# Adaptive scale and shift as per-partition columns, applied after the transpose, in an eight-core decoder step

## The chip, the cores and the metric

The kernel runs on all 8 cores of one Trainium2 chip, one program with different data on each. The time is the device time of the slowest core, in microseconds (us). A verdict compares medians of several executions.

## The reference, cut to what matters

One mixer layer. The change concerns only the first lines: how h is made from x.

```python
def _pre(x, c, norm_g, w_ada, b_ada, w_in):
    mod = jnp.einsum("nd,de->ne", jax.nn.silu(c), w_ada) + b_ada      # w_ada is 1024 x 3072
    shift, scale, gate = jnp.split(mod[:, None, :], 3, axis=-1)
    h = _rmsnorm(x, norm_g) * (1.0 + scale) + shift
    z = jnp.einsum("nld,de->nle", h, w_in)
    return _split_proj(z), gate
```

z is cut into 14 parts (pooling, dilated attention, short convolution, windowed attention), each branch makes its rows, and `x + gate * (y @ w_out)` with a last RMSNorm is stored. There are 2048 prompt rows with one c, and eight sample rows, each with its own c.

## The kernel before, in words

Each core holds 1412 columns of h, transposed (model dimension on partitions): its share of prompt rows, their halo, and a sample row. They are made in 11 tiles, `TILE_ORDER`, most of 128 rows; the tenth in order (`SAMPLE_AT` = 9) has 68 rows: three copies of the sample row, one of the shift, and 64 prompt rows.

The first stage, "values", makes h and multiplies it by the 512 (for the first five tiles 384) columns of w_v. All full-precision products of h are three float32r products of a high and a low part (`three`, lines 658 to 660), 24 instructions a tile (`values`, 707). For tile i: SyncE loads 128 rows of x (`x_load`, 498); ScalarE squares and sums them and takes the root (`square`, 979); VectorE takes the reciprocal and multiplies the rows by it and by the scale in one instruction (`x_norm`, `times_scale`, 1241); TensorE transposes them in 8 pieces into PSUM (`x_turn`, 694, line 704); ScalarE rounds PSUM to the high part (`high_part`, 990); VectorE subtracts it (`low_part`, 1250); then TensorE multiplies, ScalarE copies the result out (`evac`, 1021, line 1029), and POOL stores it (`v_store`).

The scale comes from w_ada, read in 12 blocks of 1 MB (128 partitions x 4 x 512 floats), two for each 512 columns of mod: scale first, then shift, then gate (`ADA_ORDER`). In `strips` (662, line 675) the silu of c is the stationary operand, 32 columns wide, and the 512 columns of w_ada move past it; four strips of PSUM hold partial sums. VectorE adds the bias (`part`, 1203). `spread` (679) sums the strips with a column of ones and copies the row to all 128 partitions; `scale_chunk` (1210) makes (1 + scale) g of it for the prompt. `sample_row` (687) and `sample_rows` (1215) do it for the sample row, `add_shift` (1226) adds the shift to its rows. The prompt's shift goes through the products as one column of h and is added to the results.

w_v arrives in four blocks of 512 KB in the two buffers `w_raw`, is rounded by ScalarE (`raw_high`, 995, line 1019), and its low part is made by VectorE for two blocks and by POOL for two (line 579).

The order of every engine is written by hand. SyncE issues all these loads from one queue, in order, so that a wait ahead of one load holds all behind it: c, two blocks of w_ada, bias, constants, two blocks of w_v, a block of w_ada, g (512 KB), x 0, a block of w_ada, two of w_v, x 1 to 5, and then line 535's list. There are two buffers for w_ada and four for x. `x_load` i waits until tile i - 4 is transposed, `ada_load` n until block n - 2 is multiplied. ScalarE runs, for each i, high_part(i), then the squares of tiles ahead (from i = 3 on square(i + 4)), then evac(i - 1). TensorE runs values(i), x_turn(i + 2), and `strips` after values 1, 3, 6 and 8.

After the 11 tiles the projections (`project`, 751) read h 26 times against w_in, and attention and the output projection follow. These stages aren't edited, but for the counts of their waits.

Of the kernel before, what the change touches and what calls it, by code (L numbers as in the profile page):

```python
# [137 lines left out]
def build_program(nc, a):  # L138

    with ExitStack() as ctx:  # L140
# [49 lines left out]
        ada = [Plan(ring_at + 8192 * b).put(f"ada{b}", [P, 4, 512]) for b in range(2)]  # L190

# [6 lines left out]
        s_bc = st.put("s_bc", [P, D])  # L198
        shift_rows = st.put("shift_rows", [4, D])
        mod = st.put("mod", [P, 3 * D])  # L200
        g_bc = st.put("g_bc", [P, D])
        c_silu = st.put("c_silu", [P, KD, 32])
        c_sb = Plan(ha_at).put("c_sb", [P, KD, 2])
# [93 lines left out]
        ada_loaded = [sem(f"ada_loaded{b}") for b in range(2)]  # L297
        x_loaded = [sem(f"x_loaded{b}") for b in range(4)]
        raw_loaded = [sem(f"raw_loaded{b}") for b in range(2)]
        zeroed = sem("zeroed")  # L300
# [9 lines left out]
        scale_ready = sem("scale_ready")  # L310
# [6 lines left out]
        x_shifted = sem("x_shifted")  # L317
# [156 lines left out]
        ADA_ORDER = (2, 3, 0, 1, 4, 5)  # L474

        def mod_chunk(j):
            c = 512 * ADA_ORDER[j]
            return mod[:, c:c + 512]

# [11 lines left out]
        def _(sp):  # L491
            def ada_load(n):
                j, r = ADA_ORDER[n // 2], n % 2
                if n >= 2:
                    sp.wait_ge(strip_half, n - 1)
                sp.dma_start(ada[n % 2][:], wv[:, 4 * r:4 * r + 4, 512 * j:512 * j + 512]).then_inc(ada_loaded[n % 2], 16)

            def x_load(i):
                c0, rows = TILES[TILE_ORDER[i]]
                if i >= 4:  # L500
                    sp.wait_ge(xt_done, i - 3)
                sp.dma_start(x_in[i % 4][0:rows, :], a["x_rows"][c0:c0 + rows, :]).then_inc(x_loaded[i % 4], 16)

            def raw_load(r):
                if 2 <= r < 4 + NT + 2:
# [4 lines left out]
                if r < 4:  # L510
                    sp.dma_start(w_raw[r % 2][:].rearrange("p (k c) -> p k c", k=2), a["w_v"][:, 2 * r:2 * r + 2, :]).then_inc(
                        raw_loaded[r % 2], 16)
                elif r < 4 + NT:
                    sp.dma_start(w_raw[r % 2][:], a["w_tiles"][r - 4]).then_inc(raw_loaded[r % 2], 16)
                else:
                    sp.dma_start(w_raw[r % 2][:], a["w_out"][r - 4 - NT]).then_inc(raw_loaded[r % 2], 16)
# [5 lines left out]
            sp.dma_start(mod[0:2, :], a["b_ada"]).then_inc(mod_loaded, 16)  # L522
            sp.dma_start(consts[:, 0:C_EARLY], a["const"][:, 0:C_EARLY]).then_inc(const_loaded, 16)
            raw_load(0)
            raw_load(1)
            ada_load(2)
            sp.dma_start(g_bc[:], a["norm_g"]).then_inc(mod_loaded, 16)
            x_load(0)
            ada_load(3)
            raw_load(2)  # L530
            raw_load(3)
            for i in range(1, 6):
# [31 lines left out]
        def _(pool):  # L564
# [11 lines left out]
            for r in range(2, 4):  # L576
                pool.wait_ge(raw_hi, r + 1)
                k = slice(2 * r, 2 * r + 2)
                nc.gpsimd.tensor_tensor(wv_lo[:, k, :], w_raw[r % 2][:].rearrange("p (k c) -> p k c", k=2),
# [4 lines left out]
            pool.wait_ge(row_done, 6)  # L584
# [57 lines left out]
            for k in range(Y):  # L642
                r = 4 + NT + k
                pool.wait_ge(raw_loaded[r % 2], 16 * (r // 2 + 1))
# [11 lines left out]
        def _(pe):  # L656
# [4 lines left out]

            def strips(j):

                b = 4 + j if j < 2 else 6
                if j == 2:
                    pe.wait_ge(scale_ready, 2)
                if j == 4:
                    pe.wait_ge(row_copied, 4)
                if j > 2:
                    pe.wait_ge(part_ready, j)  # L670
                for r in range(2):
                    n = 2 * j + r
                    pe.wait_ge(ada_loaded[n % 2], 16 * (n // 2 + 1))
                    for c in range(4):
                        m = pe.matmul(psum[32 * c:32 * c + 32, b, :], c_silu[:, 4 * r + c, :], ada[n % 2][:, c, :],  # L675
# [3 lines left out]
            def spread(j):  # L679

                pe.wait_ge(part_ready, j + 1)
                if j == 5:
                    pe.wait_ge(gate_ready, 1)
                pe.matmul(bank(6 + j if j < 2 else 7), consts[:, C_SELP:C_SELP + 1].broadcast_to([P, P]), mod_chunk(j),
                          start=True, stop=True).then_inc(bc_done, 1)

            def sample_row(n, j, rows):

                if n >= 2:
                    pe.wait_ge(row_copied, n - 1)  # L690
                pe.matmul(psum[0:rows, 6 + j % 2, :], consts[:, C_SELS:C_SELS + rows], mod_chunk(j),  # L691
                          start=True, stop=True).then_inc(row_done, 1)

            def x_turn(i):
                rows = TILES[TILE_ORDER[i]][1]
                if i == SAMPLE_AT:
                    pe.wait_ge(x_shifted, 1)
                else:
                    pe.wait_ge(x_scaled, i + 1)
                if i >= 2:  # L700
                    pe.wait_ge(h_ready, i - 1)
                dst = turned(i, rows)
                for k in range(KD):
                    m = pe.transpose(dst[:, k, :], x_in[i % 4][0:rows, k * P:k * P + P], ident[0:rows, 0:rows])  # L704
                m.then_inc(xt_done, 1)

            def values(i):
# [6 lines left out]
                if i == 0:  # L714
                    split_done(pe, 1)
                    split_done(pe, 3)
                hi, lo = h_cols(1, c0, c0 + rows), h_cols(0, c0, c0 + rows)
                for k in range(KD):
                    m = three(psum[0:rows, i % 2, 0:w], hi[:, k, :], lo[:, k, :], wv_hi[:, k, 0:w], wv_lo[:, k, 0:w],
                              k == 0, k == KD - 1)  # L720
                m.then_inc(group_done, 1)

            pe.wait_ge(c_ready, 1)
            strips(0)
            pe.wait_ge(const_loaded, 16)
            spread(0)
            strips(1)
            spread(1)
            x_turn(0)
            x_turn(1)  # L730
            for i in range(11):
# [3 lines left out]
                if i in (1, 3, 6, 8):  # L735
                    strips({1: 2, 3: 3, 6: 4, 8: 5}[i])
                if i == 4:
                    pe.wait_ge(part_ready, 4)
                    for j in range(4):
                        sample_row(j, j, 68 if j < 2 else 4)  # L740
# [220 lines left out]
            for t in range(NT):  # L961
                project(t)
                if t == 0:
                    spread_shift()
                    for j in range(4, 6):
                        sample_row(j, j, 1)
# [11 lines left out]
        def _(act):  # L978
            def square(i):
                rows = TILES[TILE_ORDER[i]][1]  # L980
                act.wait_ge(x_loaded[i % 4], 16 * (i // 4 + 1))
                if i:
                    act.wait_ge(sumsq, i)
                nc.scalar.activation(junk_x[0:rows, :], x_in[i % 4][0:rows, :], ACT.Square,  # L984
# [5 lines left out]
            def high_part(i):  # L990
                c0, rows = TILES[TILE_ORDER[i]]
                act.wait_ge(xt_done, i + 1)
                nc.scalar.copy(h_cols(1, c0, c0 + rows), turned(i, rows)).then_inc(hi_ready, 1)
# [756 lines left out]
```

## Time and profile before

| | |
|---|---|
| median of 3 runs | 411.03 us |
| the three runs | 411.03, 412.83, 407.69 us |
| span of the profiled execution, slowest core (3) | 408.5 us |
| spans of the eight cores | 396.2 to 408.5 us |
| TensorE busy, slowest core | 358.5 us (88%) |
| VectorE, ScalarE, POOL busy | 179.8, 141.0, 94.1 us |
| moved from and to HBM by that core | 47.97 and 4.57 MB |

The profiled execution has no time beside its span; the span is from the first to the last instruction of the slowest core. In the rows, PE is TensorE's matmul, PEld its weight load, DVE VectorE, ACT ScalarE, POOL GpSimd, SPq SyncE's queue. A float32 matmul is two instructions in the rows, a float32r one or a transpose is one.

### The profile page before, as it was taken

Reading aid. Unit: us, or ns where it says so; the run is one execution under the profiler, and the core shown is the slowest. Engines: PE = TensorE matmul, PEld = TensorE weight load, DVE = VectorE, ACT = ScalarE, POOL = GpSimd, SP = SyncE. Lnnn points to the kernel's source line nnn. Section 1 sums busy time; section 2 is a strip of 40 time slices with the busy share of each in tenths; the row PEclk is TensorE's granted clock in tenths of the full one; section 3 lists DMA queues with packets and bytes.
Section 4 is the critical chain, followed back from the end, with each engine's and each line's share of the span. In section 5 each row is a group of like instructions: output and inputs, shape, how many; then the busy total and the mean of one; then the engine's idle time right before and its main releaser. Section 6 shows DMA issues by size and latency. Waiting matters only on the chain.

```text
span 408.5 us, 5849 instructions; the slowest of 8 cores (396.2 to 408.5 us)
## 1 busy us (share of the span) xinstructions
PE 358.5 (88%) x2372; PEld 300.4 (74%) x2372; DVE 179.8 (44%) x324; ACT 141.0 (35%) x249; POOL 94.1 (23%) x66
## 2 busy tenths in 40 slices
PE   1156989999999999999896959989999798989993
PEld 0005977577589799999895859779888687877682
DVE  2146543722211414023567535564464667571434
ACT  1226552241220322133331154225457457460132
POOL 0005010010010200070796000100219557760000
PEclk9999999999999999998796989999999689566998
DMA  7994898719820422079326933462011311500002
GB/s 205 263 284 185 247 288 220 246 52 285 327 93 0 126 114 99 5 197 321 110 100 73 171 124 133 77 110 97 2 53 53 104 53 53 207 2 0 0 2 103
DMA packets 18371, 52.91 MB, mean 130 GB/s; under 512 B 2711, under 2 KB 3000, under 8 KB 18214
## 3 DMA queue, kind: packets, MB, share of 16 engines
q1 hardware_dynamic: 15544, 43.88, 36.7%
q0 software_dynamic: 2800, 8.65, 7.8%
q8 instruction: 19, 0.31, 0.4%
q14 instruction: 8, 0.07, 0.0%
HBM read 47.97 MB, written 4.57 MB: 129 GB/s over the span
## 4 chain that ended last, share of the span: by engine, by line
PE 68%; DMA 19%; DVE 8%; issue 2%; ACT 2%; SPq 0%; DVEq 0%; ACTq 0%
PE psum L658 15%; PE psum L659 14%; PE psum L660 14%; DMA ada<-w_ada 8%; DMA w_raw<-w_tiles 6%; PE psum L803 5%; PE psum L842 5%; PE psum L817 4%; DMA g_bc<-norm_g 3%; DMA x_in<-x_rows 2%; PE psum L675 2%; DVE w_lo L1275 1%; PE psum L704 1%; PE psum L691 1%; DVE lg L1444 1%
## 5 line engine op out<-in xcount | busy, mean ns | idle before, releaser
L658 PE MATMUL psum<-h_hi_b,w_hi 128*128 128x260 f32 (+3 forms) x288 | 89.0, 309 | 10.1 <-DVE z_c L1365 4.6
L659 PE MATMUL psum<-h_lo_b,w_hi 128*128 128x260 f32 (+3 forms) x288 | 88.1, 306 | 0.0
L660 PE MATMUL psum<-h_hi_b,w_lo 128*128 128x260 f32 (+3 forms) x288 | 87.8, 305 | 0.0
L658 PEld LDWEIGHTS psum<-h_hi_b,w_hi 128*128 128x128 f32 x288 | 58.1, 202 | 12.3 <-DVE w_lo L1275 6.8
L659 PEld LDWEIGHTS psum<-h_lo_b,w_hi 128*128 128x128 f32 x288 | 58.4, 203 | 0.0
L660 PEld LDWEIGHTS psum<-h_hi_b,w_lo 128*128 128x128 f32 x288 | 58.3, 202 | 0.0
L1275 DVE TENSOR_TENSOR w_lo<-w_raw,w_hi 128x1024 fp32r<-128x1024 f32 x26 | 34.1, 1314 | 49.2 <-ACT w_hi L1019 46.2
L1019 ACT CAST w_hi<-w_raw 128x1024 fp32r<-128x1024 f32 x26 | 27.1, 1047 | 37.5 <-DMA w_raw<-w_tiles 19.6
L650 POOL TENSOR_SCALAR w_raw<-w_raw,y_t 128x1024 f32<-128x1024 f32 x8 | 24.4, 3051 | 30.5 <-DVE wo L1285 30.5
L675 PE MATMUL psum<-ada,c_silu 128*32 128x512 f32 x96 | 15.8, 754 | 11.8 <-DMA ada<-w_ada 11.8
L571 POOL DMA_DIRECT2D v_dram<-v_stage x11 | 6.2, 566 | 76.7 <-ACT v_stage L1029 76.7
L842 PE MATMUL psum<-v,p_t 128*128 128x64 f32 x168 | 21.6, 284 | 2.5 <-DVE o_nat L1462 2.5
L842 PEld LDWEIGHTS psum<-v,p_t 128*128 128x128 f32 x168 | 21.2, 204 | 2.7 <-issue 2.7
L1462 DVE TENSOR_SCALAR o_nat<-psum,stats 128x64 f32<-128x64 f32 x20 | 5.7, 284 | 38.1 <-PE psum L837 22.9
L1118 ACT COPY p_t<-psum 128x1024 f32<-128x1024 f32 x12 | 12.1, 1012 | 26.3 <-PE psum L817 26.3
L984 ACT ACTIVATE gate_bc<-x_in 128x1024 f32<-128x1024 f32 (+1 forms) x11 | 11.6, 1059 | 26.5 <-DMA x_in<-x_rows 26.5
L616 POOL TENSOR_TENSOR v<-v,vb 128x1920 f32<-128x1920 f32 (+2 forms) x3 | 17.3, 5781 | 15.2 <-DMA dec_vn<-v_dram 15.2
L817 PE MATMUL psum<-consts,lg 128*128 128x128 f32 (+1 forms) x128 | 20.3, 302 | 0.0
L658 PE MATMUL psum<-wv_hi,h_hi_b 128*128 128x512 f32 (+1 forms) x48 | 20.1, 419 | 0.0
L1103 ACT ACTIVATE lg<-lg,stats 128x1024 f32<-128x1024 f32 (+1 forms) x20 | 19.0, 951 | 1.7 <-DVE stats L1444 1.7
L653 POOL TENSOR_TENSOR s_acc<-s_acc,w_raw 128x1024 f32<-128x1024 f32 x8 | 18.8, 2356 | 0.7
L659 PE MATMUL psum<-wv_lo,h_hi_b 128*128 128x512 f32 (+1 forms) x48 | 19.0, 395 | 0.0
(237 smaller groups left out, 672.4 us busy)
## 6 DMA issues: line engine op xcount, KB each, us to landing
w_raw<-w_tiles SPq DMA_DIRECT2D x26, 512.0 KB, 4.9
ada<-w_ada SPq DMA_DIRECT2D x12, 1024.0 KB, 10.3
x_in<-x_rows SPq DMA_DIRECT2D x10, 512.0 KB, 8.5
w_raw<-w_out SPq DMA_DIRECT2D x9, 512.0 KB, 3.4
w_raw<-w_v SPq DMA_DIRECT2D x4, 512.0 KB, 11.4
consts<-const SPq DMA_DIRECT2D x1, 1947.0 KB, 14.1
v<-v_dram POOLq DMA_DIRECT2D x4, 384.0 KB, 7.9
v<-v_dram POOLq DMA_DIRECT2D x1, 1536.0 KB, 14.0
```

Of the source, the lines that this page charges most:

```text
L650: nc.gpsimd.tensor_scalar(w_raw[r % 2][:], w_raw[r % 2][:], y, None, ALU.mult).then_inc(ys_weighed, 1)
L653: nc.gpsimd.tensor_tensor(s_acc[:], s_acc[:], w_raw[r % 2][:], ALU.add).then_inc(ys_added, 1)
L658: pe.matmul(out, hi, mhi, start=start, stop=False)
L659: pe.matmul(out, hi, mlo, start=False, stop=False)
L660: return pe.matmul(out, lo, mhi, start=False, stop=stop)
L675: m = pe.matmul(psum[32 * c:32 * c + 32, b, :], c_silu[:, 4 * r + c, :], ada[n % 2][:, c, :], start=(r == 0), stop=(r == 1))
L803: m = pe.matmul(psum[r0:r1, b, at:at + k_.shape[-1]], q_, k_, start=True, stop=True)
L817: m = pe.transpose(psum[0:w, 4 + x // 512, x % 512:x % 512 + P], lg[s % 3][:, x:x + w], ident)
L842: pe.matmul(out, pt[:, P * x:P * x + P], v, start=(x == 0), stop=False)
L1019: nc.scalar.copy(dst, raw).then_inc(raw_hi, 1)
L1103: nc.scalar.activation(lg[s % 3][:, 0:u.width], lg[s % 3][:, 0:u.width], ACT.Exp, scale=-1.0, bias=stats[:, c:c + 1], accum_out=stats[:, c ...
L1275: dve.tensor_tensor(dst, raw, hi.bitcast(F32), ALU.subtract).then_inc(raw_split, 1)
```

## The change: what it does

- x rows are multiplied by their reciprocal root alone (`unit_rows`), transposed, and the PSUM result is multiplied by the scale, now a column for each partition and k, into a float32 tile `hf` in SBUF (it reuses the x buffer; `full_part`). `high_part` and `low_part` read `hf`. The sample's columns get scale and shift there.
- The eight columns of scale and eight of shift (for prompt and sample at once) come from `mod_columns`: 128 x 128 blocks of w_ada are the stationary operand, and the two columns of silu(c) move, 32 matmuls a call. Four calls replace `strips` 0 to 3, `spread` 0 and 1 and the first four `sample_row`. The gate's strips stay.
- g and the bias of scale and shift are loaded as 24 rows of 128 and transposed once; g's 512 KB are gone.
- Four buffers for w_ada instead of two, five for x instead of four, four separate ones for w_v.
- The orders of SyncE, TensorE, ScalarE and VectorE are rewritten.

```diff
             def ada_load(n):
-                if n >= 2:
-                    sp.wait_ge(strip_half, n - 1)
+                if 4 <= n < 8:
+                    sp.wait_ge(mod_mm, n // 2 - 1)
+                elif n in (8, 9):
+                    sp.wait_ge(mod_mm, 4)
+                elif n >= 10:
+                    sp.wait_ge(strip_half, n - 9)
             def x_load(i):
-                if i >= 4:
-                    sp.wait_ge(xt_done, i - 3)
+                if i >= 5:
+                    sp.wait_ge(h_ready, i - 4)
...
+            sp.dma_start(consts[:, 0:C_EARLY], a["const"][:, 0:C_EARLY]).then_inc(const_loaded, 16)
+            x_load(0)
+            sp.dma_start(mod_rows[0:8, :], ...)
+            sp.dma_start(mod_rows[8:24, :], ...)
             ada_load(0)
             ada_load(1)
+            x_load(1)
+            ada_load(2)
+            ada_load(3)
+            for r in range(4):
+                wv_load(r)
             sp.wait_ge(zeroed, 2)
+            sp.dma_start(mod[0:2, :], a["b_ada"][:, 2 * D:3 * D]).then_inc(mod_loaded, 16)
+            for i in range(2, 5):
                 x_load(i)
-            for what, n in ((ada_load, 4), (ada_load, 5), (x_load, 6), (x_load, 7), (ada_load, 6), (ada_load, 7), (x_load, 8),
-                            (x_load, 9), (ada_load, 8), (ada_load, 9), (x_load, 10), (ada_load, 10), (ada_load, 11)):
+            for what, n in ((ada_load, 4), (ada_load, 5), (x_load, 5), (ada_load, 6), (ada_load, 7), (x_load, 6), (x_load, 7),
+                            (ada_load, 8), (ada_load, 9), (x_load, 8), (ada_load, 10), (x_load, 9), (ada_load, 11), (x_load, 10)):
...
+            def mod_columns(m):
+                for r in range(2):
+                    ada_ready(pe, 2 * m + r)
+                for c in range(4):
+                    at = 2 * (4 * m + c)
+                    for k in range(KD):
+                        mm = pe.matmul(psum[:, 6, at:at + 2], ada[ADA_BUF[2 * m + k // 4]][:, k % 4, P * c:P * c + P],
+                                       c_silu[:, k, 0:2], start=(k == 0), stop=(k == KD - 1))
+                mm.then_inc(mod_mm, 1)
             def x_turn(i):
+                pe.wait_ge(x_scaled, i + 1)
                 if i >= 2:
-                    pe.wait_ge(h_ready, i - 1)
+                    pe.wait_ge(hf_ready, i - 1)
...
-            strips(0)
-            spread(0)
-            strips(1)
-            spread(1)
-            x_turn(0)
+            x_turn(0)
+            mod_columns(0)
             x_turn(1)
+            mod_columns(1)
             for i in range(11):
                 values(i)
                 if i + 2 < 11:
                     x_turn(i + 2)
-                if i in (1, 3, 6, 8):
-                    strips({1: 2, 3: 3, 6: 4, 8: 5}[i])
-                if i == 4:
-                    for j in range(4):
-                        sample_row(j, j, 68 if j < 2 else 4)
+                if i in (2, 4):
+                    mod_columns(2 if i == 2 else 3)
+                if i in (6, 8):
+                    strips(4 if i == 6 else 5)
                 if i in (7, 9):
                     spread(4 if i == 7 else 5)
...
             for i in range(11):                       # ScalarE
                 high_part(i)
-                for m in {0: (2,), 1: (3, 4), 2: (5, 6)}.get(i, (i + 4,)):
-                    if m < 11:
-                        square(m)
+                if i == 0:
+                    for r in range(1, 4):
+                        raw_high(r)
+                    square(2)
+                if i + 3 < 11:
+                    square(i + 3)
                 if i:
                     evac(i - 1)
...
+            def full_part(i):
+                dve.wait_ge(xt_done, i + 1)
+                x, h = turned(i, rows), hf(i)
+                if i != SAMPLE_AT:
+                    dve.tensor_tensor(h, x, scale(1, rows), ALU.mult).then_inc(hf_ready, 1)
...
+            unit_rows(0)
+            unit_rows(1)
+            scale_columns()
             for i in range(11):
+                full_part(i)
+                if i == 0:
+                    raw_low(0)
                 low_part(i)
+                if i == 0:
+                    raw_low(1)
+                if i + 2 < 11:
+                    unit_rows(i + 2)
+                if i in (7, 9):
+                    part(4 if i == 7 else 5)
+                if i == 5:
+                    shift_columns()
```

## Rows read from the trace of the kernel before

**Rows 1.** Spans and mean granted clock of the slowest and the fastest core.

```profile
core 3: 408.5 us, clock 0.925
core 7: 396.2 us, clock 0.942
```

**Rows 2.** Chain of waits of core 3, two loads: start, length, what.

```profile
40.57 12.79 DMA ada<-w_ada
...
54.53 11.58 DMA ada<-w_ada
```

**Rows 3.** Stretches: busy us (count) by engine, PEclk, DMA share, GB/s; core 3, then core 7.

```profile
20.00:30.00 10.00, 5.84 (x18) 0.91 (x18) 3.56 (x6) 2.73 (x4) 0.00 (x0) 1.00 0.97 283
...
40.00:60.00 20.00, 20.00 (x131) 18.27 (x130) 9.34 (x11) 9.25 (x18) 1.85 (x3) 1.00 0.92 314
...
100.00:120.00 20.00, 20.00 (x106) 14.93 (x99) 5.20 (x8) 4.67 (x6) 2.05 (x4) 1.00 0.41 143
```

**Rows 4.** Timeline of TensorE, core 3: start, length, line, [idle before, its cause].

```profile
11.43 1.93 PE L675 MATMUL psum<-ada,c_silu 128*32 128x512 f32 x8 [1.47 <-DMA ada<-w_ada]
...
27.87 1.93 PE L675 MATMUL psum<-ada,c_silu 128*32 128x512 f32 x8 [0.81 <-DMA ada<-w_ada]
...
34.43 1.97 PE L704 MATMUL psum<-consts,x_in 128*128 128x128 f32 x8 [1.74 <-DVE x_in L1241]
...
39.34 0.67 PE L658 MATMUL psum<-wv_hi,h_hi_a 128*128 128x384 f32 x1
...
46.04 0.42 PE L658 MATMUL psum<-wv_hi,h_hi_a 128*128 128x384 f32 x1
...
50.32 1.04 PE L704 MATMUL psum<-consts,x_in 128*128 128x128 f32 x8
```

**Rows 5.** Chain of waits of core 3, the small steps among the tiles.

```profile
72.46 3.53 PE psum L691 x8
...
97.19 0.91 PE psum L684 x2
...
103.67 0.87 PE psum L704 x8
104.54 1.85 PE psum L675 x16
```

**Rows 6.** Timeline of ScalarE, core 3.

```profile
45.45 0.48 ACT L1029 COPY v_stage<-psum 128x384 f32<-128x384 f32 x1 [1.97 <-PE psum L660]
...
57.76 1.06 ACT L984 ACTIVATE gate_bc<-x_in 128x1024 f32<-128x1024 f32 x1 [0.54 <-DMA x_in<-x_rows]
...
67.90 1.06 ACT L984 ACTIVATE gate_bc<-x_in 128x1024 f32<-128x1024 f32 x1 [7.12 <-DMA x_in<-x_rows]
...
69.28 0.46 ACT L1029 COPY v_stage<-psum 128x384 f32<-128x384 f32 x1
69.64 1.02 ACT L993 CAST h_hi_b<-psum 128x1024 fp32r<-128x1024 f32 x1
...
118.57 0.59 ACT L1029 COPY v_stage<-psum 128x512 f32<-128x512 f32 x1 [4.03 <-PE psum L660]
```

**Rows 7.** Timeline of core 3: VectorE's low part of h, POOL's of w_v.

```profile
70.69 1.23 DVE L1253 TENSOR_TENSOR h_lo_b<-psum,h_hi_b 128x1024 fp32r<-128x1024 f32 x1 [1.32 <-ACT h_hi_b L993]
...
31.48 5.11 POOL L579 TENSOR_TENSOR wv_lo<-w_raw,wv_hi 128x1024 fp32r<-128x1024 f32 x2 [31.04 <-ACT wv_hi L1019]
```

**Rows 8.** The tile of w_ada's blocks: its twelve 1 MB loads, issue to landing.

```profile
DMA to landing us min/median/max: 6.7/10.3/14.4
```

**Rows 9.** Chain of waits, core 3: fourteen instructions with 128x128 weights and 64 moving columns.

```profile
300.89 1.51 PE psum L842 x14
...
319.96 3.22 PE psum L842 x14
```

**Rows 10.** Stretches of core 3: 320 to 322 (columns as in 3), and line 895 alone (TensorE, weight load, clock, DMA).

```profile
320.00:322.00 2.00, 2.00 (x10) 2.00 (x10) 0.00 (x0) 1.71 (x3) 1.92 (x2) 0.50 0.00 0
...
272.40:273.20 0.80, 0.69 (x6) 0.69 (x6) 1.00 0.88 323
```

More of the change, by code:

```diff
@@ L190, in build_program @@
         ada = [Plan(ring_at + 8192 * b).put(f"ada{b}", [P, 4, 512]) for b in range(2)]
+        wv_far = [Plan(hb_at + 4096 * b).put(f"wv_far{b}", [P, D]) for b in range(2)]
         st = Plan(rest_at)
@@ L197, in build_program @@
         x_in = [st.put(f"x_in{b}", [P, D]) for b in range(4)]
[L198 to L201, printed above, removed]
+        ada += [st.put(f"ada{b}", [P, 4, 512]) for b in range(2, 4)]
+        x_in.append(st.put("x_in4", [P, D]))
+        mod = st.put("mod", [P, D])
         c_silu = st.put("c_silu", [P, KD, 32])
+        mod_rows = st.put("mod_rows", [24, P])
+        mod_cols = st.put("mod_cols", [P, 24])
+        s_col = st.put("s_col", [P, KD, 2])
+        shift_col = st.put("shift_col", [P, KD, 2])
         c_sb = Plan(ha_at).put("c_sb", [P, KD, 2])
@@ L474, in build_program, with ada_ready, hf @@
         ADA_ORDER = (2, 3, 0, 1, 4, 5)
+        ADA_BUF = (0, 1, 2, 3, 0, 1, 2, 3, 2, 3, 2, 3)
+        def ada_ready(eng, n):
+            eng.wait_ge(ada_loaded[ADA_BUF[n]], 16 * ADA_BUF[:n + 1].count(ADA_BUF[n]))
         def mod_chunk(j):
-            c = 512 * ADA_ORDER[j]
+            c = 512 * (j - 4)
             return mod[:, c:c + 512]
+        def hf(i):
+            rows = TILES[TILE_ORDER[i]][1]
+            return x_in[i % 5][:, 0:KD * rows].rearrange("p (k t) -> p k t", t=rows)
         def half(j):
@@ L1072, in _ @@
             act.wait_ge(const_loaded, 16)
+            square(0)
+            square(1)
             raw_high(0)
[L1074 to L1078 removed]
             for i in range(11):
                 high_part(i)
[L1081 to L1083 removed]
+                if i == 0:
[4 more added lines that the diff above has]
+                    square(i + 3)
                 if i:
@@ L1203, in part, with pairs, both, scale_columns @@
             def part(j):
-                dve.wait_ge(strip_half, 2 * j + 2)
-                if j == 0:
-                    dve.wait_ge(mod_loaded, 32)
-                dve.tensor_tensor(mod_chunk(j), mod_chunk(j), bank(4 + j if j < 2 else 6), ALU.add).then_inc(part_ready, 1)
-            def scale_chunk(j):
-                dve.wait_ge(bc_done, j + 1)
-                dve.scalar_tensor_tensor(s_bc[:, half(j)], bank(6 + j), 1.0, g_bc[:, half(j)], ALU.add, ALU.mult).then_inc(
-                    scale_ready, 1)
-            def sample_rows():
-                for j in range(4):
-                    dve.wait_ge(row_done, j + 1)
-                    if j < 2:
-                        g = g_bc[0:68, half(j)]
-                        m = dve.scalar_tensor_tensor(g, psum[0:68, 6 + j % 2, :], 1.0, g, ALU.add, ALU.mult)
-                    else:
-                        m = dve.tensor_copy(shift_rows[:, half(j)], psum[0:4, 6 + j % 2, :])
-                    m.then_inc(row_copied, 1)
-            def add_shift():
-                dve.wait_ge(x_scaled, SAMPLE_AT + 1)
-                x = x_in[SAMPLE_AT % 4][0:4, :]
-                dve.tensor_tensor(x, x, shift_rows[:], ALU.add).then_inc(x_shifted, 1)
-            def root_inverse(i):
+                dve.wait_ge(strip_half, 2 * j - 6)
+                if j == 4:
+                    dve.wait_ge(mod_loaded, 16)
+                dve.tensor_tensor(mod_chunk(j), mod_chunk(j), bank(6), ALU.add).then_inc(part_ready, 1)
+            def pairs(at):
+                return psum[:, 6, at:at + 16].rearrange("p (k n) -> p k n", n=2)
+            def both(c):
+                return mod_cols[:, c:c + KD].unsqueeze(2).broadcast_to([P, KD, 2])
+            def scale_columns():
+                dve.wait_ge(mod_mm, 2)
+                link(dve.tensor_tensor(s_col[:], pairs(0), both(16), ALU.add))
+                link(dve.scalar_tensor_tensor(s_col[:], s_col[:], 1.0, both(0), ALU.add, ALU.mult))
+            def shift_columns():
+                dve.wait_ge(mod_mm, 4)
+                dve.tensor_tensor(shift_col[:], pairs(16), both(8), ALU.add).then_inc(part_ready, 1)
+                dve.wait_ge(part_ready, 1)
+            def unit_rows(i):
                 rows = TILES[TILE_ORDER[i]][1]
```

173 lines of the change are left out of this document (70 added, 103 removed).

## The prediction, on record before the changed kernel ran

> **What bounds the kernel now.** I read the spans of the cores first, then the chain of waits, stretches by time, and the timelines of the first stage, because nothing behind it is edited. The cores end within 12 us of each other [rows 1]. On core 3, the slowest, the chain passes through loads of w_ada up to 66 us [rows 2], and the DMA moves 283 GB/s at a share of 0.97 [rows 3]: the first 66 us are loads and TensorE together. From there it is TensorE. On core 7 TensorE is busy 20.00 of 20 us in each of the four stretches from 40 to 120 us, first and last shown [rows 3]. The copy-out of the last of the 11 tiles, the end of this stage, starts at 118.57 us on core 3 [rows 6]. So time added to TensorE there, or holes between its tiles, arrives at the end one for one; the 289.9 us behind it are taken as they are. The profiled span of 408.5 us lies 2.5 us under the median, 411.03; I add 2.5 to each span. Two per cent (8 us) is about what a measurement tells from no change.
>
> **The price of one `mod_columns`.** It is 32 float32 matmuls, 64 instructions, each with 128 columns of weights and 2 moving ones. No row has that. The nearest: fourteen instructions with the same weights and 64 moving columns take 1.51 us, 0.108 each, and, at another place, 3.22 us, 0.230 each [rows 9]; the granted clock there is 0.50, the lower level of 1.2 GHz [rows 10]. With 1 moving column and weights of 6 rows by 128 columns, six instructions take 0.69 us, 0.115 each [rows 10], so few moving columns save nothing, the weight load sets the pace. One call is then 64 x 0.108 = 6.9 us at the upper level and 64 x 0.230 = 14.7 us at the lower; `strips`, which it replaces, took 1.85 us [rows 5].
>
> Which level? In 320 to 322 us TensorE is busy 2.00 of 2 us in matmul and in weight load and still holds 0.50 [rows 10]. The work there is the 64-column one. With 2 columns the array does less still. So I take the lower level for the two calls ahead of the tiles, which start after idle time, and for the two among the tiles, which start at the upper level, the middle, (6.9 + 14.7) / 2 = 10.8 us, with both ends kept.
>
> The Trainium skill says otherwise (TensorE: Matmul & The Clock Gate, "The HAM clock gate"): the clock is released by how busy the engine has been, and weight loads without a gap would be busy. By that each call would be near 6.9 us; this is the second rival. The row at 320 us speaks against it.
>
> **The head, up to the first product.** Before, the second block of w_ada was there at 11.43 us and the fourth at 27.87 [rows 4]. Now 0.1 MB of constants and 0.5 MB of x go ahead of the first; at 0.26 to 0.28 MB/us [rows 3] that is some 2.5 us more, and half a us for issues: 14.5. The fourth has g and two blocks of w_v (1.5 MB) fewer ahead and x 1 (0.5) more: 3.4 to 4 earlier, 24.5. Then: first call 14.5 + 14.7 = 29.2; x_turn(1), cold as in the row, 1.97 [rows 4], 31.2; second call 14.7, 45.9. Behind it: two small instructions for the scale, 0.5; full_part 1.2, as a 1024-wide VectorE instruction from PSUM takes [rows 7]; high_part 1.05, low_part 1.23 [rows 6, 7]: 49.9 for the first product, against 39.34 [rows 4]. That is +10.6; at the upper level it would be 35.4, -3.9.
>
> **Tile 0.** ScalarE now runs raw_high(1) to (3) behind high_part(0), 1.05 each, and POOL's two parts of 2.55 each [rows 7] come behind those: the last block of w_v is ready 6.1 us after the first product, then six instructions of 24. So 7.1 us, to 57.0. Before it was 45.3 - 39.34 = 6.0 [rows 4, 6] against 4.3 for a later one of that width (46.04 to 50.32 [rows 4]); a start at the lower level costs 1.6.
>
> **Up to the fourth call.** x_turn(2), (3), (4) at 0.95 and values 1 and 2 at 4.3: 11.45, to 68.5. mod_columns(2) 10.8: 79.3. Values 3 after a slow start 5.9, x_turn 0.95, values 4 4.3, x_turn 0.95: 91.4. mod_columns(3) 10.8: call its end M = 102.2. Loads up to x 7 (3.5 MB behind x 4) are long there.
>
> **Two holes behind it.** SyncE issues w_ada 8 and 9 only when the fourth call has ended, and x 8 stands behind them. ScalarE runs high_part(5), square(8), evac(4), high_part(6): square(8) waits for x 8, and what values(6) needs stands behind it. The same three loads (two blocks, one x) took 67.90 - 57.76 = 10.1 us before, from one x landed to the next [rows 6]; with the issue, M + 10.7. From there square and root 1.38, evac 0.36 (67.90, 69.28, 69.64 [rows 6]), high 1.05, low 1.23 [rows 7], 4.0 in all: values(6) starts at M + 14.7. TensorE was free at M + 8.1 (values(5) 5.6 + 1.6 for the slow start, x_turn 0.9). Hole: 6.6. In the old order x 8 went ahead of blocks 8 and 9, and ScalarE's wait of 7.12 us [rows 6] lay under two tiles.
>
> The second is its repeat. w_ada 10 waits for the first half of strips(4), which follows values(6), and x 9 stands behind it; square(9) holds high_part(7). values(6), a slow start again, 7.2; x_turn 0.9; half of strips 0.95: M + 23.8. A 1 MB block lands no sooner than 6.7 us after its issue [rows 8], x 9 (0.27 MB) 0.9 later: M + 31.4. Then 4.1: values(7) at M + 35.5, where TensorE was free at M + 24.7. Hole: 10.8. The third in this row, x 10, has most of values(7) as cover, and costs nothing; without the cover it would be up to 4.
>
> The rest: values(7) 7.2, x_turn 0.5, spread 0.9 [rows 5], values(8) 5.6 (a 512-wide tile: 98.1 to 103.67 [rows 5]), x_turn 0.9, strips 1.9, values(9) 5.6, spread 0.9, values(10) 5.6: M + 64.6 = 166.8. Gone are four sample_rows, 3.53 [rows 5], and four strips, which is in this sum since it counts only what is left.
>
> **At nothing.** VectorE has unit_rows (about 1), full_part 1.2, low_part 1.2 a tile, 3.4 us beside 5 to 6 of TensorE; before 2.6. If the cover goes, as behind the holes, it is in the 4.0. g's 0.5 MB, the five x and four w_ada buffers shorten loads that no longer bound. Past the stage w_in's blocks and late constants are issued some 40 us ahead of its end: no wait is added.
>
> **Sum.** 166.8 - 118.6 = +48.2; span 408.5 + 48.2 = 456.7, time **459 us**.
>
> **The rivals.**
> 1. The calls among the tiles keep the upper level (weights still warm from the tiles). Each is 6.9, -3.9 twice, and no slow start in values(3), -1.6: 450. For it: the 1.51 us row, with wide work around it. Against: 2 columns are far fewer than 64.
> 2. The upper level from the first call on (after a short start at the lower). The head ends at 35.4, -14.5, and rival 1's -9.4: 435. Against it the 320 us row.
> 3. The lower level, but the holes don't open, if the loads land under values(5) and (6): -6.6 - 10.8 - 3.2 for the two slow starts: 438. It would need 2.5 MB in some 4 us, against 10.1 in the row.
> 4. Not slower: TensorE is the sole bound and never leaves the upper level, since weight loads keep it busy and the loads run ahead. Head 35.4, tile 0 to 42.5, the rest 11.45 + 6.9 + 10.5 + 6.9 gives M = 78.3, and 42.4 behind it without holes: 120.7, +2.1, so 413. It decides when a call costs under 7 us and x 8 lands within M + 2.5. For it: the loads of the head start sooner, core 7 has no holes today. Against: the order of ScalarE.
>
> **How the numbers follow.** The forecast 0.45; rival 1 0.20; rival 2 0.15; rival 3 0.10; rival 4 0.05; still less than rival 4, by cheaper weight loads than any row of 128 columns shows, 0.02; 0.03 above. The two ends of a call among the tiles move 459 by 7.8 each way, 451 to 467. I give 430 to 468, which leaves out rival 4 and the tails. Faster 0.02 (what is under rival 4), within 2% (to 419) 0.05, slower 0.93.
>
> **What would show it.** In the timeline of TensorE 64 instructions on w_ada, some 14.7 us twice ahead of the first product, about 10.8 twice later, granted clock 0.50 in the stretches; first product near 50; ScalarE's squares of tiles 8 and 9 with waits for x of many us, and TensorE idle 6 to 11 us ahead of values(6) and (7); the last copy-out near 167. The forecast is wrong if a call takes 7 us at the granted clock 1.00, or if TensorE goes from values(5) to (7) without idle time. Should the stages behind take other than some 290 us on the slowest core, the sum fails there.

## The result, and the profile after

The changed kernel takes 464.62 us (median of 4 runs, 461.98 to 468.25); the kernel before 410.26 us (4 runs, 407.69 to 412.83). The ratio is 1.131, 95% interval 1.122 to 1.141: slower. The forecast was 459 us, range 430 to 468. In some executions some cores of one die have a lower granted clock than the others; the ratios leave those executions out, and where too few others were left, none is given.

The spans and clocks of the slowest and the fastest core, to be held against [rows 1], and from the page the busy times of the slowest, core 2:

```profile
core 2: 460.2 us, clock 0.909
...
core 4: 444.8 us, clock 0.914
```

```profile
PE 388.3 (84%) x2553; PEld 344.8 (75%) x2553; DVE 181.5 (39%) x330; ACT 141.3 (31%) x249; POOL 93.7 (20%) x66
...
L695 PE MATMUL psum<-c_silu,ada 128*128 128x2 f32 x256 | 47.3, 322 | 1.0 <-DMA ada<-w_ada 1.0
L684 PE MATMUL psum<-wv_hi,h_hi_b 128*128 128x512 f32 (+1 forms) x48 | 22.1, 460 | 25.5 <-DVE h_lo_b L1285 25.5
```

Those two groups are 72.8 us, more than the loss; the strips, the sample rows and some waits of the head, which are gone, stand against them. The four calls of `mod_columns` keep TensorE 47.3 us, and the products of the 512-wide tiles wait 25.5 us for the low part of h (18.3 to 25.5 on the eight cores, 21.5 in the mean). All other engines were busy about as long as before.

TensorE's timeline, against [rows 4]: start, length, and in brackets the idle time ahead and its cause.

```profile
14.25 13.78 PE L695 MATMUL psum<-c_silu,ada 128*128 128x2 f32 x64 [0.96 <-DMA ada<-w_ada]
...
29.63 13.65 PE L695 MATMUL psum<-c_silu,ada 128*128 128x2 f32 x64
47.35 0.69 PE L684 MATMUL psum<-wv_hi,h_hi_a 128*128 128x384 f32 x1 [4.07 <-DVE h_lo_a L1285]
...
65.64 10.74 PE L695 MATMUL psum<-c_silu,ada 128*128 128x2 f32 x64
...
87.73 9.09 PE L695 MATMUL psum<-c_silu,ada 128*128 128x2 f32 x64
...
113.75 0.80 PE L684 MATMUL psum<-wv_hi,h_hi_b 128*128 128x512 f32 x1 [9.06 <-DVE h_lo_b L1285]
...
140.09 0.79 PE L684 MATMUL psum<-wv_hi,h_hi_b 128*128 128x512 f32 x1 [16.47 <-DVE h_lo_b L1285]
```

The first product starts at 47.35 us; the two holes are ahead of values(6) and values(7). Their cause isn't VectorE, which only stands last in the row: ScalarE's timeline, against [rows 6], shows it.

```profile
109.45 1.06 ACT L1010 ACTIVATE gate_bc<-x_in 128x1024 f32<-128x1024 f32 x1 [24.27 <-DMA x_in<-x_rows]
...
111.02 0.48 ACT L1058 COPY v_stage<-psum 128x384 f32<-128x384 f32 x1
111.39 1.05 ACT L1019 CAST h_hi_b<-x_in 128x1024 fp32r<-128x1024 f32 x1
...
135.89 1.06 ACT L1010 ACTIVATE gate_bc<-x_in 68x1024 f32<-68x1024 f32 x1 [23.45 <-DMA x_in<-x_rows]
...
169.55 0.59 ACT L1058 COPY v_stage<-psum 128x512 f32<-128x512 f32 x1 [4.04 <-PE psum L686]
```

ScalarE waits 24.27 us for x 8 and 23.45 for x 9; the rounding of the tile that TensorE wants next (L1019) stands behind. The last copy-out starts at 169.55 us, 51.0 later than in [rows 6]. From there to the end it is 460.2 - 169.5 = 290.7 us, before 289.9. So the whole loss, 51.7 us of span, lies in the edited stage. The cores differ by up to 12.5 us there; the mean of the eight last copy-outs is 167.6 us, before 116.2, and 51.4 later.

SyncE's queue shows why x came so late, and the stretches (columns as in [rows 3]) what the DMA did meanwhile:

```profile
96.85 0.93 SPq L517 DMA_DIRECT2D ada<-w_ada  x2
97.82 0.50 SPq L524 DMA_DIRECT2D x_in<-x_rows  x1
122.82 0.37 SPq L517 DMA_DIRECT2D ada<-w_ada  x1
123.23 0.41 SPq L524 DMA_DIRECT2D x_in<-x_rows  x1
123.68 0.37 SPq L517 DMA_DIRECT2D ada<-w_ada  x1
124.09 1.98 SPq L524 DMA_DIRECT2D x_in<-x_rows  x1
126.12 1.21 SPq L541 DMA_DIRECT2D w_raw<-w_tiles  x2
```

```profile
122.00:126.00 4.00, 1.62 (x16) 0.26 (x8) 0.00 (x0) 0.00 (x0) 0.00 (x0) 1.00 0.13 33
126.00:130.00 4.00, 0.00 (x0) 0.00 (x0) 0.00 (x0) 0.00 (x0) 0.00 (x0) 0.61 0.89 239
130.00:136.00 6.00, 0.00 (x0) 0.00 (x0) 0.00 (x0) 0.11 (x1) 0.00 (x0) 0.50 1.00 265
```

The two blocks are issued at the end of the fourth call (87.73 + 9.09 = 96.82), and x 8 behind them. x 9 is issued at 123.23 and ScalarE has it at 135.89, 12.7 us later.

Last, the clock inside the second half of the first call and inside the third, core 2:

```profile
20.00:24.00 4.00, 4.00 (x20) 4.00 (x21) 0.00 (x0) 0.00 (x0) 0.00 (x0) 1.00 1.03 250
...
66.00:68.00 2.00, 2.00 (x20) 2.00 (x20) 1.06 (x1) 0.90 (x1) 0.28 (x1) 1.00 0.26 98
68.00:70.00 2.00, 2.00 (x15) 2.00 (x15) 1.79 (x3) 1.49 (x4) 0.00 (x0) 0.71 0.00 0
70.00:72.00 2.00, 2.00 (x11) 2.00 (x11) 0.27 (x1) 0.00 (x0) 0.00 (x0) 0.50 0.00 0
```

In the third call matmul and weight load are both busy 2.00 of 2 us throughout, with the same instruction all the time; the granted clock goes from 1.00 to 0.50, that is from 2.4 to 1.2 GHz, and the rate from 20 to 11 instructions in 2 us. In the first two calls the row of the clock reads 1.00 as well, but 20 instructions in 4 us are the pace that goes with 0.50 later. There the length of the calls tells the level, not the row.

### The profile page after: what moved, and what is told of

The parts are those of the page before. It is cut to its first block, busy times and chain, and to the rows that moved or that the text cites. A ratio compares the mean times of both kernels' runs of the same rounds, so it can differ in the third digit from the quotient of the medians.

```text
span 460.2 us, 6220 instructions; the slowest of 8 cores (444.8 to 460.2 us)
## 1 busy us (share of the span) xinstructions
PE 388.3 (84%) x2553; PEld 344.8 (75%) x2553; DVE 181.5 (39%) x330; ACT 141.3 (31%) x249; POOL 93.7 (20%) x66
## 4 chain that ended last, share of the span: by engine, by line
PE 67%; DMA 14%; DVE 9%; ACT 4%; issue 3%; POOL 1%; SPq 1%; DVEq 0%; ACTq 0%
PE psum L684 13%; PE psum L685 12%; PE psum L686 12%; PE psum L695 10%; DMA w_raw<-w_tiles 7%; DMA x_in<-x_rows 5%; PE psum L829 4%; PE psum L868 4%; PE psum L843 3%; DVE w_lo L1307 3%; DMA ada<-w_ada 2%; PE psum L733 2%; ACT w_hi L1048 1%; DVE lg L1470 1%; POOL wv_lo L605 1%
## 5 line engine op out<-in xcount | busy, mean ns | idle before, releaser
L684 PE MATMUL psum<-h_hi_b,w_hi 128*128 128x260 f32 (+3 forms) x288 | 88.2, 306 | 12.6 <-ACT gates L1089 5.3
L685 PEld LDWEIGHTS psum<-h_lo_b,w_hi 128*128 128x128 f32 x288 | 56.9, 197 | 0.0
L686 PEld LDWEIGHTS psum<-h_hi_b,w_lo 128*128 128x128 f32 x288 | 56.8, 197 | 0.0
L1307 DVE TENSOR_TENSOR w_lo<-w_raw,w_hi 128x1024 fp32r<-128x1024 f32 x26 | 35.6, 1372 | 49.2 <-ACT w_hi L1048 48.4
L695 PEld LDWEIGHTS psum<-c_silu,ada 128*128 128x128 f32 x256 | 47.4, 292 | 1.3 <-issue 1.3
L695 PE MATMUL psum<-c_silu,ada 128*128 128x2 f32 x256 | 47.3, 322 | 1.0 <-DMA ada<-w_ada 1.0
L684 PE MATMUL psum<-wv_hi,h_hi_b 128*128 128x512 f32 (+1 forms) x48 | 22.1, 460 | 25.5 <-DVE h_lo_b L1285 25.5
L684 PEld LDWEIGHTS psum<-wv_hi,h_hi_b 128*128 128x128 f32 (+1 forms) x48 | 10.0, 207 | 30.6 <-DVE h_lo_b L1285 26.7
L1010 ACT ACTIVATE gate_bc<-x_in 128x1024 f32<-128x1024 f32 (+1 forms) x11 | 11.6, 1055 | 58.5 <-DMA x_in<-x_rows 58.5
L1285 DVE TENSOR_TENSOR h_lo_b<-x_in,h_hi_b 128x1024 fp32r<-128x1024 f32 (+1 forms) x6 | 6.9, 1142 | 42.1 <-ACT h_hi_b L1019 42.1
L685 PE MATMUL psum<-wv_lo,h_hi_b 128*128 128x512 f32 (+1 forms) x48 | 20.6, 429 | 0.0
L686 PE MATMUL psum<-wv_hi,h_lo_b 128*128 128x512 f32 (+1 forms) x48 | 20.4, 425 | 0.0
L642 POOL TENSOR_TENSOR v<-v,vb 128x1920 f32<-128x1920 f32 (+2 forms) x3 | 16.5, 5525 | 16.9 <-DMA dec_vn<-v_dram 16.9
## 6 DMA issues: line engine op xcount, KB each, us to landing
ada<-w_ada SPq DMA_DIRECT2D x12, 1024.0 KB, 10.5
```

Source lines behind the costliest of these rows:

```text
L642: nc.gpsimd.tensor_tensor(t, t, vb[:, c].unsqueeze(1).broadcast_to([P, n, c.stop - c.start]), ALU.add).then_inc(v_shifted, 1)
L684: pe.matmul(out, hi, mhi, start=start, stop=False)
L685: pe.matmul(out, hi, mlo, start=False, stop=False)
L686: return pe.matmul(out, lo, mhi, start=False, stop=stop)
L695: mm = pe.matmul(psum[:, 6, at:at + 2], ada[ADA_BUF[2 * m + k // 4]][:, k % 4, P * c:P * c + P], c_silu[:, k, 0:2], start=(k == 0), stop=( ...
L1307: dve.tensor_tensor(dst, raw, hi.bitcast(F32), ALU.subtract).then_inc(raw_split, 1)
```

## The experiments

The theory behind the forecast had two prices, by its rivals 2 and 3 24 and 21 us: TensorE is at its lower clock level in the calls though it never pauses in them, since few columns move (the clock), and SyncE's order holds x 8 and x 9 behind w_ada, which opens two holes (the order). The rivals: the clock doesn't depend on the columns (the 128 x 128 weight loads or what stood ahead set it), or VectorE's and ScalarE's longer work for each tile is what is late (the chain). The letters in an expectation are those it gives itself.

**1. x 8 and x 9 ahead of the blocks of w_ada.**

```diff
-(ada_load, 8), (ada_load, 9), (x_load, 8), (ada_load, 10), (x_load, 9), (ada_load, 11), (x_load, 10)
+(x_load, 8), (x_load, 9), (ada_load, 8), (ada_load, 9), (x_load, 10), (ada_load, 10), (ada_load, 11)
```

> The changed kernel with one edit: x 8 and x 9 are issued ahead of blocks 8 and 9 of w_ada, x 10 ahead of block 10. Theory A (the order is what opens the two holes ahead of values(6) and values(7), 25.5 us in the profile, with a slow start of 1.6 us behind each): both holes go, and the two blocks land under two tiles; 464.6 - 25.5 - 3.2 = 436, TensorE idle under 2 us ahead of each of the two tiles. Theory B (the loads themselves are too much for that stretch, whatever their order): the same bytes are waited for at the strips, so the holes move there and the time stays above 450. Theory C (the multiply behind the transpose keeps VectorE late): little change, above 458.

436.63 us (434.45 to 439.73), ratio to the kernel before 1.070 (1.062 to 1.079), so 28.0 us less than the changed kernel. From the waits of TensorE (us in all, times, longest) and its timeline, core 5:

```profile
PE psum L684 <- DVE h_lo_a L1285: 4.1, 1, 4.1
PE psum L733 <- DVE x_in L1265: 3.1, 1, 3.1
```

```profile
65.97 11.11 PE L695 MATMUL psum<-c_silu,ada 128*128 128x2 f32 x64
...
89.63 10.90 PE L695 MATMUL psum<-c_silu,ada 128*128 128x2 f32 x64
```

The waits for h_lo_b are gone, 21.5 us in the mean of the cores, and with them two slow starts behind idle time, 1.6 us each by the prediction; the mean last copy-out is at 142.6 us, 25.0 sooner. The calls are as dear as before. That shows the order's part and its size: seven loads in another order, 28 us. It also speaks against the chain, since nothing was taken from VectorE.

**2. The other way to the same cure:** ScalarE squares tile i + 2 instead of i + 3, so that the rounding TensorE waits for stands ahead of the square that waits for x. SyncE's order stays.

```diff
-                    square(2)
-                if i + 3 < 11:
-                    square(i + 3)
+                if i + 2 < 11:
+                    square(i + 2)
```

> The changed kernel with ScalarE's squares one tile later: square(i + 2) behind high_part(i) in place of square(i + 3); SyncE's order as changed. Theory A: high_part(6) and (7) no longer stand behind the waits for x 8 and x 9. x 8 arrives as values(6) ends, x 9 some 9 to 13 us behind the half of strips(4), so only x_turn(9) is held, 5 to 8 us, and the two holes of 25.5 us shrink to one of that size; 444 to 449. Theory B (loads too slow in any order): both holes stay, above 458. Theory C (VectorE late): no change, above 460.

449.65 us (447.72 to 452.9), ratio 1.105 (1.091 to 1.119), just above the range expected: 15.0 us back of the 28. The mean last copy-out is at 155.0 us, 12.6 sooner. Core 5, waits and ScalarE's timeline:

```profile
PE psum L733 <- DVE x_in L1264: 11.9, 3, 6.7
...
PE psum L684 <- DVE h_lo_b L1284: 1.1, 1, 1.1
```

```profile
131.03 1.06 ACT L1010 ACTIVATE gate_bc<-x_in 68x1024 f32<-68x1024 f32 x1 [12.46 <-DMA x_in<-x_rows]
```

x still comes late, but the tiles already transposed go ahead; what is left of the holes moved to the transpose of the late tile (L733). The cause is the late load; behind it ScalarE's order doubled the cost.

**3. 128 moving columns instead of 2.** The two columns of silu(c) are followed by 126 of zeros, the results stay the same, and they fill two banks of PSUM. 64 times as many columns move.

```diff
-mm = pe.matmul(psum[:, 6, at:at + 2], ada[...][:, k % 4, P * c:P * c + P], c_silu[:, k, 0:2], ...)
+mm = pe.matmul(psum[:, 6 + m % 2, P * c:P * c + P], ada[...][:, k % 4, P * c:P * c + P], c_wide[:, k, :], ...)
```

> The changed kernel, but each matmul of mod_columns moves 128 columns, the two of silu(c) and 126 zeros, into two banks of PSUM; weights, counts and results are the same. At the lower clock 128 columns cost what the weight load costs, so by itself it saves nothing. Theory A1 (too few moving columns keep TensorE's clock at the lower level): the clock rises, the calls take about 9, 7.3, 7.3 and 7.3 us in place of 13.8, 13.7, 10.7 and 9.1, the first product comes 11 us sooner, one slow start goes; 464.6 - 11.5 - 5.2 - 1.6 = 446. Theory A2 (the clock follows how long the engine has been busy, or the calls are slow for another reason, such as the reads of w_ada's blocks): the calls keep their lengths, 464 within 2.

441.48 us (439.07 to 442.66), ratio 1.084 (1.075 to 1.093): 23.1 us less for more work. TensorE's timeline of core 3, a stretch in the first call and one in the fourth, and the waits:

```profile
14.93 9.14 PE L695 MATMUL psum<-consts,ada 128*128 128x128 f32 x64 [1.04 <-DMA ada<-w_ada]
...
24.79 7.31 PE L695 MATMUL psum<-consts,ada 128*128 128x128 f32 x64
...
71.71 7.31 PE L695 MATMUL psum<-consts,ada 128*128 128x128 f32 x64
```

```profile
20.00:24.00 4.00, 4.00 (x38) 4.00 (x37) 0.00 (x0) 0.00 (x0) 0.00 (x0) 1.00 0.96 357
...
72.00:74.00 2.00, 2.00 (x20) 2.00 (x20) 0.00 (x0) 0.00 (x0) 0.00 (x0) 1.00 0.00 0
```

```profile
PE psum L685 <- DVE h_lo_b L1286: 25.5, 2, 15.3
```

The clock's part is shown: same weights, same count, same place, and in the third and fourth call the granted clock stays 1.00. In the first call 38 instructions run in the 4 us that held 20. No run stands between 2 and 128 columns. The calls took 13.78, 13.65, 10.74 and 9.09 us, together 47.3; now 9.14 and three times 7.31, together 31.1, which is 16.2 less. The mean last copy-out is at 149.5 us, 18.1 sooner: the calls and the slow starts behind two of them. That is what was expected, 18.3; the time gained more, 23.1. In the mean of four executions each, the slowest core of the changed kernel lay 8.8 us above the mean of the eight spans, here 5.4; this is 3.4 us of the difference, the rest is open. The added columns cost nothing: at the upper level 20 instructions run in 2 us with 2 columns (66 to 68 us, above) as with 128 (0.114 us each over a call); with 2 at the lower it is 0.213. TensorE's weight load is busy all the time in both. The holes are untouched: the two parts are separate.

Here the Trainium skill (TensorE: Matmul & The Clock Gate, "LDWEIGHTS (loading the stationary operand)") has the time of the load go with the columns of the weights; by its formula an estimate for 128 is 107 ns. The 0.114 us at the upper level is near it, the 0.213 at the lower is twice that. The rule of the Trainium skill that the prediction weighed (TensorE: Matmul & The Clock Gate, "The HAM clock gate") puts the level down to how busy the engine has been. It doesn't hold in this kernel: TensorE was busy 2.00 of 2 us, and the clock fell.

**4. The multiplication by the scale done twice** for each full tile (1.22 us more on VectorE; the same result is written twice).

```diff
+                    link(dve.tensor_tensor(h, x, scale(1, rows), ALU.mult))
```

> The changed kernel with the multiply behind the transpose (full_part) made twice for each prompt tile, with the same result: 1.2 us of VectorE more a tile, ten times. Theory A (that instruction is hidden among the tiles and on the path only ahead of the first product): +1.2 to +3, 466 to 468. Theory C (VectorE is late in each tile): up to +12, 474 to 477.

463.13 us (461.04 to 464.06), ratio 1.136 (1.126 to 1.147): in time no different from the changed kernel, and under the 466 to 468 expected. TensorE's waits on core 7:

```profile
PE psum L684 <- DVE h_lo_b L1286: 23.6, 2, 15.4
...
PE psum L684 <- DVE h_lo_a L1286: 5.9, 3, 5.3
```

The mean last copy-out is at 172.0 us, 4.4 later. The doubled instruction shows where there is no cover: the wait for h_lo_a ahead of the first product is 5.3 us instead of 4.1, and it stands once behind each hole; three times 1.22 are 3.7 us. Under the other tiles TensorE doesn't wait for it. A cost in every full tile would be three times that. So the chain falls as a cause, and the step "at nothing" stands for the covered tiles; the 4.4 us didn't show in the time.

**5. Both cures together** (1 and 3).

> The changed kernel with both edits at once: x 8 and x 9 ahead of blocks 8 and 9 of w_ada, and 128 moving columns in mod_columns. Theory A (two separate causes, TensorE the bound between them): the gains add, 28 us of the order and 20 to 23 of the clock, 464.6 - 28 - 21 = 415. Theory B (with shorter calls the loads become the bound): TensorE waits for blocks of w_ada or for x, and the time is 422 or more.

419.11 us (413.36 to 421.84) beside 409.04 for the kernel before, ratio 1.024 (1.013 to 1.036): whether it is more than 2% slower isn't shown. It lies between the 415 and the 422 of the two theories. Core 3, one stretch of the former holes and the last copy-out:

```profile
79.00:99.00 20.00, 20.00 (x108) 15.38 (x107) 9.84 (x13) 6.99 (x11) 1.08 (x2) 1.00 0.61 180
```

```profile
122.32 0.59 ACT L1058 COPY v_stage<-psum 128x512 f32<-128x512 f32 x1 [4.03 <-PE psum L687]
```

TensorE has no hole and holds the upper level: what the prediction's fourth rival described. It gave 120.7 us for this last copy-out; it was 120.3 to 122.8 on the eight cores. By the medians the two cures take back 45.5 us of 54.4, less than 28.0 and 23.1 added up; by the mean last copy-out they take back 46.1 of 51.4, more than 25.0 and 18.1 added up. So the two gains add in the stage; why the time falls short is open. In five of these six executions two or more cores had a granted clock of 0.90 or less. The mean, 121.5, is 5.3 us later than before. What stays is TensorE's own work. From the first product to the last copy-out it is 85.2 us in the mean, before 77.9; two calls of 7.31 us in place of two strips of 1.85 and the sample rows' 3.53 [rows 5] make 7.4.

**6. The same columns without loading w_ada as weights.** The four calls are replaced: w_ada moves past the silu of c again (`strips`, 16 instructions of 512 columns), VectorE copies the four strips to SBUF, and four float32 matmuls per 512 columns, with a selecting matrix that moves, sum the strips and turn them into columns at once. SyncE's order is that of run 1.

```diff
-            for k in range(KD):
-                mm = pe.matmul(psum[:, 6, at:at + 2], ada[...][:, k % 4, P * c:P * c + P], c_silu[:, k, 0:2], ...)
+            mm = pe.matmul(psum[:, 7, at:at + 2], strip_sums[:, m % 2, P * c:P * c + P],
+                           consts[:, C_SELS + 2:C_SELS + 4], start=True, stop=True)
```

> The changed kernel with the loads' order of the run above, and with the columns made in another way: the strips of the kernel before (silu(c) stationary, 512 columns of w_ada moving, 1.9 us for a block pair) also for scale and shift, a copy of the strips by VectorE, and 4 matmuls a pair with the strips stationary and 2 selecting columns, which sum the strips and turn them at once (8 instructions in place of 64). The scale is still applied behind the transpose. Theory A (the price of the change is the 64 weight loads a call, and the columns as such cost nothing): the first product near 35, 74 us from there to the end of the stage, 4 to 8 us under the kernel before; 403 to 407. Theory C (scaling behind the transpose, or the new order of the engines, costs by itself): 412 or more, with VectorE or ScalarE as the releaser of the values' matmuls.

407.23 us (8 runs, 403.82 to 408.61) beside 409.04 (11 runs, 403.48 to 416.78) for the kernel before: 1.8 us less, where 4 to 8 were expected. Core 1:

```profile
19.86 1.70 PE L691 MATMUL psum<-consts 128*128 128x2 f32 x8
...
31.07 0.69 PE L682 MATMUL psum<-wv_hi,h_hi_a 128*128 128x384 f32 x1 [4.08 <-DVE h_lo_a L1290]
...
51.41 0.95 PE L691 MATMUL psum<-consts 128*128 128x2 f32 x8
```

```profile
107.87 0.59 ACT L1056 COPY v_stage<-psum 128x512 f32<-128x512 f32 x1 [4.03 <-PE psum L684]
```

The last copy-out starts at 106.8 to 108.4 us on the eight cores, before at 113.6 to 118.6; the means are 107.7 and 116.2. Of these 8.5 us the first product has 7.5: it starts at 30.9 us in the mean, before at 38.3. So nearly all of the gain is made in the head, where g's load is gone and the loads and their buffers are ordered anew. From there to the last copy-out it is 76.8 us instead of 77.9. What scale as a column is worth by itself no run shows.

**7. The same, with all four blocks of w_v split ahead of tile 0.**

```diff
-            raw_high(0)
+            for r in range(4):
+                raw_high(r)
```

> As the run before, and w_v is split ahead of the first tile: ScalarE rounds all four blocks before high_part(0), VectorE makes its two low parts before the scale's columns. Theory A: tile 0 no longer waits for POOL's 5.1 us, which stood 0.8 us on the path beside a slow start, and high_part(0) waits for no more than the last block of w_v, there by 31 us; 1 to 2 us less than the run before, 402 to 405. If w_v's last block lands after 33 us, the same or up to 2 us more.

407.03 us (405.01 to 410.0), no gain; the last copy-outs are at 109.7 to 112.3, in the mean 3.3 us later than in run 6. The 1 to 2 us expected of it didn't come. TensorE's waits on core 0:

```profile
PE psum L682 <- DVE h_lo_a L1289: 5.3, 1, 5.3
PE psum L691 <- DVE consts L1249: 3.7, 1, 3.7
```

On run 6 the same two were 4.1 and 0.8: what was moved ahead of tile 0 holds up tile 0, and the 0.8 us on wv_lo that it removed were less.

**8. Kernel 6 once more, on a second chip** (runs 5 to 7 were on the first, runs 1 to 4 on this one).

> The kernel of e6_select_sp unchanged, on other chips perhaps. In it the last copy-out of the stage started at 106.8 to 108.4 us on all cores, 6 to 10 us sooner than in the kernel before, while its time was 407.2 against 409.0 us. If the rest of the kernel costs as much as in the kernel before, the time is 402 to 405 us, 5 to 8 us under the kernel before. If an earlier stage is given back in the rest (the granted clock of one die was lower there), it is 407 to 409 us again, within 1% of the kernel before.

408.82 us (12 runs, 401.89 to 410.53) beside 412.15 (17 runs, 406.11 to 428.22). The stage again ends sooner (105.9 to 110.6 us, mean 108.5). So by medians over all executions it is 1.8 and 3.3 us under the kernel before, where its first stage ends 8.5 and 7.7 us sooner than in the profile of that kernel. Where the cores' granted clock was over 0.90 the gain arrives: median span 392.9 (44 cores) against 400.8 (80) on the first chip, 395.3 (72) against 401.7 (110) on the second. But in 19 of its 20 executions on the two chips at least two cores stood at 0.90 or less, and one of these ended last; of the kernel before it was 13 of 28. Of kernel 5 it was 5 of 6, of kernel 7 8 of 8. Why is open: no run was made for it. Kernel 6 is thus well faster than the changed kernel, and not shown faster than the kernel before by its median.

## Why the prediction was right, and which of its terms were off

Both halves of the mechanism came out as forecast: slow calls, and two holes made by the order of the loads. One of its readings had less under it than the prediction took it to have, and some terms were right by luck or mis-sized. Its terms:

| step | predicted | measured, core 2 |
|---|---|---|
| second block of w_ada there | 14.5 | 14.25 |
| calls 1 and 2 | 14.7 each | 13.78, 13.65 |
| first product | 49.9 | 47.35 |
| tile 0 | 7.1 | 7.3 |
| call 3 | 10.8 | 10.74 |
| call 4, its end M | 10.8, 102.2 | 9.09, 96.8 |
| x 8 there; hole | M + 10.7; 6.6 | M + 12.6; 9.06 |
| x 9 there; hole | M + 31.4; 10.8 | M + 39.1; 16.47 |
| last copy-out | 166.8 | 169.5 |
| behind it | 289.9 | 290.7 |

- **The level of the clock** came out as forecast, in part by luck. It was read from one row of other work [rows 10]. Those fourteen instructions stand behind 2.50 us of idle time, and the same fourteen without a gap ahead had run at the upper level:

```profile
300.73 1.67 PE L842 MATMUL psum<-v,p_t 128*128 128x64 f32 x14
...
319.96 3.22 PE L842 MATMUL psum<-v,p_t 128*128 128x64 f32 x14 [2.50 <-DVE o_nat L1462]
```

So the long row may as well show a slow start after idle time. It didn't bear the step to few columns as the cause; run 3 does. Rival 1, the upper level in the calls among the tiles, is excluded by the stretches at 0.50. Rival 2 is excluded by the lengths of the first two calls. The 0.50 that the prediction named as a sign doesn't stand in the rows of these two, which read 1.00.
- **The price at the lower level** was a little too dear: 0.230 us per instruction came from 64 moving columns, with 2 it is 0.213. That is 1.0 us for each of the first two calls, and most of the 2.5 us at the first product.
- **The middle for the calls among the tiles** (10.8) meets the third call of core 2, 10.74, by luck. On the eight cores the third and the fourth take 8.6 to 11.2 us, in the mean 9.8 and 9.3. The shape is right, as the call begins at the upper level and ends at the lower, but in the mean it kept the upper level for more than half of its instructions (half at each level would be 10.5).
- **The first hole** missed by 2.5 us on core 2, where x 8 came 1.9 us later behind M; in the mean of the cores it is 6.8 us, and 6.6 was forecast. From its issue to ScalarE's square x 8 took 11.6 us on core 2 and 9.4 on core 0. Why core 2 was slower is open.
- **The second hole** is the mis-sized term: 10.8 predicted, 16.5 measured, 14.7 in the mean of the cores. x 9 was put 7.6 us behind its issue, from the shortest landing of a 1 MB block; it took 12.7 (core 0: 9.9). The stretches show two parts. From 122 to 126 us hardly anything moves (33 GB/s). From 126 to 136 us 239 x 4 + 265 x 6 = 2.5 MB arrive, of which w_ada 10 and x 9 are 1.3; the rest can only be of the loads issued behind x 9, first w_ada 11, x 10 and two w_tiles blocks within 4 us. The prediction named only what stood ahead of x 9. x 8, with 2.6 MB to move and no load issued behind it, took no longer than x 9 with 1.3 MB: 11.6 and 12.7 us on core 2, 9.4 and 9.9 on core 0. That the loads behind took their share is argued from these rows; no run held them back.
- **The loads up to x 7** behind x 4 are 5.5 MB (four blocks of w_ada and three of x), not 3.5. It changed nothing, as TensorE waited for none of them.
- **Rival 3** (the loads land under the tiles) fell by the holes themselves. **Rival 4** was not what happened, but its sum gave the last copy-out of the kernel with both faults mended, run 5, to some 2 us; its time, 413, was 6 us under the 419.1 of that run.

The errors partly cancelled: M 5.4 us early, the part behind it 8.1 too short (72.7 instead of 64.6), 0.8 in the rest, and the median lay 4.4 us above the span where 2.5 was added (1.8 of it lie between time and longest span in every execution here, the rest between the profiled execution and the median). Together 5.4: 459.2 to 464.6. The forecast is nearer than its terms.

## What to carry to other kernels

Turning a thin vector into columns by loading the wide matrix as weights pays a full weight load for each 128 x 128 block (here 7.31 us a call at the upper level), and with two moving columns the clock fell on top (8.6 to 13.8 us). Let the wide matrix move, and turn the small result: 1.85 and 0.95 us here. Before a load in an in-order queue is made to wait, ask what stands behind it and who is held by that: here one wait of SyncE became a wait of ScalarE, and that became a hole of TensorE. When a load is priced, count also the loads issued right behind it.

## What the runs showed of the hardware

- TensorE busy 2.00 of 2 us in matmul and weight load, with 2 moving columns: granted clock 1.00, 0.71, 0.50 in three stretches on end. With 128 moving columns, 126 of them zeros: 1.00 throughout the third and fourth call, and these 7.31 us instead of 8.6 to 11.2. Ahead of the tiles the second call was 7.31 us instead of 13.65.
- Idle time wasn't needed for the fall, and the work behind it pays too: the first products after call 3 took 0.52 us (a start every 0.32), those from 79.20 us on 0.34 (every 0.17).
- A float32 instruction with 128 x 128 weights took 0.114 us at the upper level with 128 moving columns, and with 2 it kept the same pace (20 in 2 us); at the lower level with 2 it took 0.213.
- In the first 43 us the row of the granted clock reads 1.00 although the instructions keep the lower pace (20 in 4 us): hold it against the pace there.
- Kernel 6 had cores at a granted clock of 0.90 or less more often than the kernel before, in 19 of 20 executions against 13 of 28 on the same chips. Kernel 5, whose first stage is longer than before, had them in 5 of 6, so the short stage alone doesn't tell it.
